# Splitting the streamed weights in one instruction for each unit of 2048 columns instead of one for each half

## What was changed

`w_hi` and `w_lo` of a split unit are now made by one ACT instruction and one DVE instruction of 128x2048 each. Each waits for both halves (their landing, and the release of both halves of `w_hi`), and each signals both at its end. Where the unit's first half lies in the last place of the ring of 9 and its second in the first, they don't lie side by side, and the unit is split in two halves as before. Loads, matmuls, sizes of the buffers and the plan stay as they are.

```diff
--- before.py
+++ after.py
@@ -239,6 +239,13 @@
 
 SPLIT = [hf for hf in range(2 * len(UNITS)) if not native(hf // 2)]
 SPLIT_OF = {hf: p for p, hf in enumerate(SPLIT)}
+
+
+def pieces(n):
+
+    if 2 * n % RAW == RAW - 1:
+        return [(2 * n, 1), (2 * n + 1, 1)]
+    return [(2 * n, 2)]
 
 
 def build(nc, x_own_in, x_pre_in, w, w_vs, wa1, wa2, params, st_conv, s0, masks, lev_mask, eye, fold_in, y, gla_p, gla_s, tails):
@@ -834,13 +841,14 @@
             def split_high(n):
                 if n >= len(UNITS) or native(n):
                     return
-                for half in range(2):
-                    hf = 2 * n + half
+                for hf, size in pieces(n):
                     p = SPLIT_OF[hf]
                     if p >= PARTS:
-                        act.wait_ge(half_done, SPLIT[p - PARTS] + 1)
-                    act.wait_ge(landed[hf % RAW], 16 * (hf // RAW + 1))
-                    nc.scalar.activation(w_hi[:, p % PARTS, :], raw[:, hf % RAW, :], ACT.Copy).then_inc(hi_ready, 1)
+                        act.wait_ge(half_done, SPLIT[p - PARTS + size - 1] + 1)
+                    for at in range(hf, hf + size):
+                        act.wait_ge(landed[at % RAW], 16 * (at // RAW + 1))
+                    nc.scalar.activation(w_hi[:, p % PARTS:p % PARTS + size, :], raw[:, hf % RAW:hf % RAW + size, :], ACT.Copy)\
+                        .then_inc(hi_ready, size)
 
             for item in PLAN:
                 kind, j, i = item
@@ -1036,12 +1044,11 @@
             def split_low(n):
                 if n >= len(UNITS) or native(n):
                     return
-                for half in range(2):
-                    hf = 2 * n + half
+                for hf, size in pieces(n):
                     p = SPLIT_OF[hf]
-                    dve.wait_ge(hi_ready, p + 1)
-                    tt(w_lo[:, p % PARTS, :], raw[:, hf % RAW, :], w_hi[:, p % PARTS, :].bitcast(F32), ALU.subtract)\
-                        .then_inc(lo_ready, 1)
+                    dve.wait_ge(hi_ready, p + size)
+                    tt(w_lo[:, p % PARTS:p % PARTS + size, :], raw[:, hf % RAW:hf % RAW + size, :],
+                       w_hi[:, p % PARTS:p % PARTS + size, :].bitcast(F32), ALU.subtract).then_inc(lo_ready, size)
 
             def deviations(rows):
 
```

## The program it belongs to

```python
def trunk(h, conv_states, gla_states, n_lead, ...):
    h = layer_norm(h, ln_in_w, ln_in_b)
    proj = h @ w_in                                   # 2048 x 16400
    cb, cc, cx, q, k, v, g, a1, ga, gb = split(proj)
    y_a = cb * short_conv(cc * cx, conv_state, conv_w)
    gk = log_sigmoid(a1 @ w_a2 + b_a2) / GATE_NORM
    o, gla_new = gla_sequence(heads(q), heads(k), heads(v), heads(gk), gla_state)
    o = rms_norm(o) * gn_w
    m = sigmoid(ga) * y_a + sigmoid(gb) * (o * silu(g))
    h = layer_norm(ALPHA * h + m @ w_o, ln1_w, ln1_b)             # w_o 2048 x 2048
    f = square(relu(h @ w1)) @ w2                                 # 2048 x 8192, 8192 x 2048
    return layer_norm(ALPHA * h + f, ln2_w, ln2_b)
```

## Baseline

| | |
|---|---|
| time, median of 3 runs | 963.95 us (963.71 to 964.18) |
| the profiled execution's own time | 964.2 us |
| its span on the slowest core | 962.4 us (cores: 950.6 to 962.4) |
| PE / PEld busy | 859.0 us (89%) / 525.9 us (55%) |
| DVE busy | 611.2 us (64%) |
| ACT busy | 520.3 us (54%) |
| DMA | 295.93 MB, 307 GB/s over the span; weight queue 91.8% of 16 engines |
| chain that ended last | DMA 41%, PE 37%, DVE 12%, ACT 6%, issue 2% |
| `raw` loads | 548 of 512 KB, median 10.6 us from issue to landing |

### Profiler output for the unedited kernel

How to read it: one execution, slowest core, us unless ns; L and a number is a source line. 1 busy time by engine, 2 the same in 40 slices (tenths; PEclk the granted TensorE clock), 3 DMA queues, 4 the chain that set the end, 5 groups by cost and what they waited for, 6 DMA issues and landing times.

```text
span 962.4 us, 9851 instructions; the slowest of 8 cores (950.6 to 962.4 us)
## 1 busy us (share of the span) xinstructions
PE 859.0 (89%) x3502; PEld 525.9 (55%) x3502; DVE 611.2 (64%) x740; ACT 520.3 (54%) x595; POOL 47.7 (5%) x92
## 2 busy tenths in 40 slices
PE   6999998899999999989988879889898888788895
PEld 4655766767777665445456545455555434343443
DVE  5396488657667656665778775655556665555555
ACT  1464757455555555445567645555555555455442
POOL 2000000000000000010220001000000000000000
PEclk9999999899999999998988879989999999999897
DMA  9898899789999978999999979999999999999992
GB/s 277 292 324 289 263 315 298 239 282 323 306 333 308 329 244 259 343 310 312 319 323 344 322 248 327 341 328 337 331 332 334 332 334 325 342 327 341 327 337 103
DMA packets 82081, 295.93 MB, mean 307 GB/s; under 512 B 9221, under 2 KB 10006, under 8 KB 82032
## 3 DMA queue, kind: packets, MB, share of 16 engines
q1 hardware_dynamic: 80560, 290.26, 91.8%
q0 software_dynamic: 1472, 5.04, 1.5%
HBM read 292.57 MB, written 2.69 MB: 307 GB/s over the span
## 4 chain that ended last, share of the span: by engine, by line
DMA 41%; PE 37%; DVE 12%; ACT 6%; issue 2%; SPq 1%; ACTq 0%; DVEq 0%
DMA raw<-in_w 39%; PE dbank L585 12%; DVE w_lo L1043 8%; PE dbank L588 6%; PE dbank L589 6%; ACT w_hi L843 5%; PE tbank L706 2%; DMA x_pre<-in_x_pre 1%; PE dbank L646 1%; PE dbank L647 1%; PE dbank L648 1%; DMA raw<-in_w_vs 1%; PE g L792 1%; PE g L613 1%; PE g L770 1%
## 5 line engine op out<-in xcount | busy, mean ns | idle before, releaser
L1043 DVE TENSOR_TENSOR w_lo<-raw,w_hi 128x1024 fp32r<-128x1024 f32 x410 | 493.5, 1224 | 287.2 <-ACT w_hi L843 280.9
L843 ACT ACTIVATE w_hi<-raw 128x1024 fp32r<-128x1024 f32 x410 | 428.9, 1057 | 295.5 <-DMA raw<-in_w 260.1
L588 PE MATMUL dbank<-w_hi,act_s 128*102 128x512 f32 x476 | 216.0, 454 | 10.5 <-DVE w_lo L1043 10.1
L589 PE MATMUL dbank<-w_lo,act_s 128*102 128x512 f32 x476 | 196.9, 414 | 0.0
L585 PE MATMUL dbank<-raw,act_s 128*102 128x512 f32 x392 | 178.6, 599 | 0.0
L588 PE MATMUL dbank<-w_hi,big 128*102 128x512 f32 (+1 forms) x240 | 106.3, 443 | 28.6 <-DVE w_lo L1043 26.5
L588 PEld LDWEIGHTS dbank<-w_hi,act_s 128*102 128x102 f32 x476 | 84.2, 177 | 58.8 <-DVE w_lo L1043 18.8
L585 PEld LDWEIGHTS dbank<-raw,act_s 128*102 128x102 f32 x392 | 66.0, 171 | 87.0 <-issue 82.6
L589 PEld LDWEIGHTS dbank<-w_lo,act_s 128*102 128x102 f32 x476 | 84.4, 177 | 34.0 <-issue 8.6
L589 PE MATMUL dbank<-w_lo,big 128*102 128x512 f32 (+1 forms) x240 | 96.7, 403 | 0.0
L588 PEld LDWEIGHTS dbank<-w_hi,big 128*102 128x102 f32 (+1 forms) x240 | 40.7, 170 | 77.1 <-DVE w_lo L1043 51.9
(11 more groups left out here) (249 smaller groups left out, 594.1 us busy)
## 6 DMA issues: line engine op xcount, KB each, us to landing
raw<-in_w SPq DMA_DIRECT2D x544, 512.0 KB, 10.6
raw<-in_w_vs SPq DMA_DIRECT2D x4, 512.0 KB, 10.4
z<-in_s POOLq DMA_DIRECT2D x4, 512.0 KB, 10.8
out_gla_s<-z POOLq DMA_DIRECT2D x4, 512.0 KB, 7.4
x_pre<-in_x_pre SPq DMA_DIRECT2D x4, 480.0 KB, 9.7
mask_core<-in_masks POOLq DMA_DIRECT2D x1, 380.5 KB, 8.6
x_own<-in_x_own SPq DMA_DIRECT2D x1, 304.0 KB, 3.1
out_y<-on SPq DMA_DIRECT2D x4, 72.0 KB, 1.7
```

Source lines behind the costliest of these rows:

```text
L588: nc.tensor.matmul(bank[0:n, :], tokens[:, kt, :], hi[:, cols], start=first, stop=False)
L589: ins = nc.tensor.matmul(bank[0:n, :], tokens[:, kt, :], lo[:, cols], start=False, stop=last)
L843: nc.scalar.activation(w_hi[:, p % PARTS, :], raw[:, hf % RAW, :], ACT.Copy).then_inc(hi_ready, 1)
L1043: tt(w_lo[:, p % PARTS, :], raw[:, hf % RAW, :], w_hi[:, p % PARTS, :].bitcast(F32), ALU.subtract)\
```

## A guess before measuring

From 600 to 900 us the weight stream sets the pace; from 200 to 300 us PE is busy throughout. Losing 0 to 4 us before 600 us and about 2 at the end was summed as +1 to +6: 966.5 us, range 959 to 976.

## On the chip

The kernel now needs 3.1% more time.

| | before | after |
|---|---|---|
| time, median | 964.18 us (963.71 to 964.88) | 995.43 us (992.35 to 1044.94) |
| ratio | | 1.0312, 95% interval 1.0296 to 1.0327 |
| span, slowest core | 962.4 us | 993.5 us (cores: 971.7 to 993.5) |
| DVE busy, ACT busy | 611.2, 520.3 us | 588.9, 486.3 us |
| PE's wait for `w_lo` | 38.5 us in 63 waits | 96.0 us in 88 waits |

The kernel became 3.1% slower; two of its five runs (1025.8 and 1044.9 us) fell in a slower state, with a lower granted clock on some cores, and the ratio and every other comparison here leave such runs out (the other three took 992.4, 994.6 and 995.4 us).

A forecast was written before the change was run, and what follows sets the result against it.

The forecast's parts named there:

- the direction: Whole kernel: slower by over 0.2% at chance 0.52, within 0.2% at 0.26, faster by over 0.2% at 0.22.
- the gain on DVE: On DVE: some 20 to 25 us given back in all, almost none of it on the path.
- The estimates of a pair: Double-size instructions: a pair takes 2.0 us on ACT and 2.35 us on DVE.
- The fixed time: Per instruction: about 0.1 us, taken from small ACT instructions of 582 ns for 512 elements.
- the saturated stage: From 600 to 900 us, DMA share 1.00: can spare one to two of about six halves in flight.
- the end: Chain from the last split halves through ACT and DVE to PE: the pair adds about 2 us.
- the loss before 600 us: Before 600 us, where the ring doesn't cover every gap: less buffering should lose 0 to 4 us.
- The delay: Split halves: the first is released 3.7 us later, the second 2.1 us later.

## Afterwards

### Why the prediction was wrong in size

**The main cause.** The kernel became 3.1% slower (ratio 1.0312) because PE gets the low parts later, and so it also frees later the native halves that it reads straight from the ring; their places are reloaded at once, 0.03 us after PE's release every time. In the kernel before, a half had its low part after one ACT and one DVE instruction, 1057 + 1224 ns; now the first half of a unit waits for its neighbour and then for 1911 + 2291 ns. Holding back PE's start on the split halves alone, with all instructions as before, gave a ratio of 1.0236 (spread otherwise: 7, 12, 4 and -1 us in the four stretches, where the change lost 13, 3, 7 and 0). Holding back only the refill of native places, so that they took from landing to reissue about what they take with the change (12.1, 10.9 and 11.1 us in three stretches, against 11.6, 10.4 and 11.2), gave 1.0316 and lengthened the same three stretches (194.0, 132.6 and 227.0 us, against 182.2, 129.7 and 223.5 on the same chip); some 8 us of that total arose elsewhere, where the change lost nothing. Holding back only the refill of split places, by 0.6 to 1.6 us where the change delays them by 1.5 to 2.4, gave 0.9994.

**Right: the direction.** Slower was forecast as the likeliest, and the gain on DVE was rightly put at 20 to 25 us, off the path: it measured 22.3 us, and ACT's was 34.0 us. The estimates of a pair, 2.0 us on ACT and 2.35 us on DVE, measured 1.91 and 2.29 us. The fixed time behind them was put at about 0.1 us and is larger: 2 x 1224 - 2291 = 157 ns on DVE and 2 x 1057 - 1911 = 203 ns on ACT. The Trainium skill, "VectorE: DVE Perf Modes", in the section on the TRN2 errata, says that each VectorE and ScalarE operation that reads SBUF pays a fixed cost however large it is, and gives an fp32 `tensor_tensor` as (N+151)/0.96 ns; the trace agrees for DVE (1224 and 2291 ns at 1024 and 2048 elements).

**Right: the saturated stage.** It was forecast that the stage in which DMA is fully busy can spare one or two loads in flight. There they fell from 6.7 to 5.3, and the stretch took 349.5 us instead of 349.9.

**Nearly right: the end.** 2 us were forecast for the longer chain behind the last landings, 3.1 us were measured (mean of the cores). The two terms, 0 to 4 and about 2 us, add up to +2 to +6 us; the +1 at the lower end of the forecast sum has no term.

**Wrong: the loss before 600 us.** This term of the sum was 0 to 4 us; it measured 22.6 us on the mean core (13.0, 2.9 and 6.7 us in three stretches) and 27.8 us on the slowest. It sank the range of 959 to 976 us: the time was 995.4 us. Three steps under it failed:

- The delay was worked out for the places of split halves (3.7 and 2.1 us) and the ring was treated as one buffer that gets smaller. But the split places have some slack: they lay free for 0.6 to 2.0 us on average before their turn, though about half of them were reloaded at once. The native places bind each time, reloaded 0.03 us after PE's release. The wait lines of the kernel before pointed there: its load queue stood 438.4 us for the matmuls of native halves and 258.2 us for low parts. A delay of low parts reaches the native places through PE, and that path wasn't followed.
- PE's wait of only 38.5 us for low parts was read as a sign that little hangs on them. It bounds what an earlier low part could bring; it doesn't bound what a later one costs. In the kernel before, PE began a first half on average 4.1, 3.7 and 4.0 us after its low part was made in loads 25 to 75, 75 to 125 and 125 to 200, but only 1.5 us after it in loads 200 to 250, and 2.3 us up to 325. The change takes more than that: from landing to low part a first half went from 3.3 to 6.5 us there (loads 200 to 250). PE's waits for low parts rose from 38.5 to 96.0 us on the slowest core. Where they cost time they rose by less: on the mean core by 4.8, 2.4 and 14.2 us in the three stretches, and by 34.4 us in the last, which hardly got longer.
- That a first half is released 2.3 us after it landed holds only where DMA is saturated (2.4 us). Before that it took 5.9, 4.8 and 3.2 us on average in the three stretches, and the change added 2.5, 2.4 and 3.3 us to it, not 3.7; for second halves 1.5, 1.3 and 2.0 us, not 2.1. So the delay itself was put somewhat too high, and what it costs much too low.

**The clock.** In loads 25 to 125, TensorE's granted clock fell from 0.98 to 0.95 of the higher level of 2.4 GHz, and PE's busy time rose from 173.6 to 181.0 us; over exactly the same matmuls, on the mean core, from 176.9 to 182.4 us, which is 5.5 of the 12.2 us by which they took longer. On the slowest core the clock was at the lower level, 1.2 GHz, once for 6.8 us before and four times for 20.4 us in all after, three of the four following a stand of PE of 2.0 to 3.2 us. As the mean of the cores it went from 0.984 to 0.951 there, and to 0.958 when only the native refills were held back: it goes along with PE's standing and adds to the loss, and no edit of these touched it by itself.

**Not the order of work on ACT or DVE.** With only the low parts in pairs, ACT worked as before and the ratio was still 1.0205; with only the high parts in pairs it was 1.0183. The two add up to more than the whole; that their waits overlap is the likely reason and wasn't tested. A loss from DVE's or ACT's other work coming late would show in PE's other waits, and these fell, from 43.4 to 24.3 us on the mean core; in the first stretch alone they rose, by 2.0 us. Freeing the places of the high and low parts one half later cost 0.54% at most, so the release in pairs has a small share.

The Trainium skill, "Perfetto Trace Analysis", section "Optimizing Scalar/DVE Operations", says that where ScalarE and VectorE aren't saturated but cause bubbles on other engines, breaking up instructions may let work be done sooner. The trace agrees in reverse: at 64% and 54% busy both had room, and merging their instructions raised PE's waits for low parts from 38.5 to 96.0 us, though over half of the rise lies where it cost no time.

**Open.** How the loss divides between PE's standing itself and the later native releases isn't settled, since the run that held back PE holds back both, and the run that held back only the native places had a somewhat larger delay early on and held back the split refills behind them in the queue. Whether split places cost something at the full delay of the change isn't shown. The span of the slowest core grew by 31 us and the mean of the cores' spans by 25; why cores drift further apart after the change wasn't tested.

### What to carry to other kernels

Before two instructions are merged between a load and its user, compare the fixed cost saved with the time by which the first result comes later, and follow that delay to every buffer place whose release binds the stream, also those that the merged instructions don't touch. A short total wait of the bottleneck bounds a gain, not a loss: for the loss, read how long results lie ready before they are used. In a ring with places freed by different engines, look first at the kind that is reloaded at once after every release; then hold back each kind alone, which shows what its delay costs.

### What the runs showed of the hardware that was not expected

The stream stays at full rate with fewer loads in flight than the kernel before kept: with 5.3 loads of 512 KB instead of 6.7 the last long stretch took the same time (349.5 and 349.9 us; 330 and 333 GB/s on the slowest core). Elsewhere the number in flight didn't tell the pace, as in loads 125 to 200, where PE is busy nearly throughout and sets it: 4.6 loads in flight on average went there with 129.7 us where split refills were late, and 4.5 with 141.4 us where PE was.
